# A fused trunk layer on one core: the first gates of the expert loop are read in parts, the first gathers are issued earlier

## The diff under test

SyncE reads the first group's gates in two parts: pieces 0 to 7 once they are written, during the rounds, and pieces 8 to 10 later. The last piece's share is copied by VectorE from the `piece` buffer. The first group's early activations are read during the rounds, too. The first two V tiles are loaded once pieces 0 to 10 are written. The first group's indices are made after the fifth choice of experts, and its first six gathers are issued in rounds 38 to 78. GpSimd's waits for the choices and the written pieces ahead of the loop are gone. In the first group VectorE takes slots 0 to 4 before it weights the first activations.

```diff
+OPEN = 8
+GATHER_AT = (38, 46, 54, 62, 70, 78)
...
+            def opening_weights(s0, s1):
+                src = gates.rearrange("s j (b i) t -> b j s (i t)", i=GROUP)[0]
+                sp.dma_start(g_in[:, 0, s0:s1].rearrange("p s i t -> p s (i t)"), src[:, s0:s1]).then_inc(s_gi[0], 16)
...
+            for i in range(2):
+                sp.wait_ge(s_gw[i], 16 * len(range(i, OPEN, 2)))
+            opening_weights(0, OPEN)
+            sp.wait_ge(s["chose"], NPT)
+            sp.wait_ge(s_eo[0], 16)
+            sp.dma_start(a_early[:, 0], early[0]).then_inc(s_er[0], 16)
             sp.wait_ge(s["elo"], 2 * NGR)
             load_u(Step(0), 0, 2)
-            early_blocks(NGR - 1, NGR)
             for i in range(2):
-                sp.wait_ge(s_gw[i], 16 * len(range(i, NG, 2)))
+                sp.wait_ge(s_gw[i], 16 * len(range(i, NG - 1, 2)))
+            opening_weights(OPEN, NG - 1)
             for e in range(2):
                 load_v(Step(0), e)
+            early_blocks(NGR - 1, NGR)
+            load_v(Step(0), 2)
+            sp.wait_ge(s_gw[1], 16 * len(range(1, NG, 2)))
             for i in range(2):
                 sp.wait_ge(s_eo[i], 16 * len(range(i, NGR, 2)))
             sp.wait_ge(s["sele"], NDT)
-            sp.wait_ge(s["chose"], NPT)
-            load_weights(Step(0), 0)
-            load_v(Step(0), 2)
...
+            def gather(table, par, u):
+                pool.indirect_dma_start(out=gath[:, u % GB, :], out_offset=None, in_=table,
+                                        in_offset=bass.IndirectOffsetOnAxis(ap=idx12[:, par, u:u + 1], axis=0)
+                                        ).then_inc(s_g[u % GB], 16)
...
+                if r in GATHER_AT:
+                    pool.wait_ge(s["idx"], 1)
+                    gather(a["peer_u"], 0, GATHER_AT.index(r))
...
-            pool.wait_ge(s["chose"], NPT)
-            for i in range(2):
-                pool.wait_ge(s_gw[i], 16 * len(range(i, NG, 2)))
...
-                for u in range(PER):
+                for u in range(GB if edge == "first" else 0, PER):
...
                 if q == PIECES - 1:
                     choose(CHOSEN[4])
-            dve.wait_ge(s["gmat"], ND // 4)
+                    indices(0, 0)
+            dve.wait_ge(s["gst"], ND // 4)
+            step(v.tensor_copy(g_in[:, 0, NG - 1], piece[:, (NG - 1) % 2, 0:GROUP]))
...
-                dve.wait_ge(s_gi[par], g(8, 16 - 8 * par))
+                dve.wait_ge(s_gi[par], g(8, 32 - 24 * par))
...
                 if edge == "first":
+                    slots(0, 1, 2, 3, 4)
                     weighted(g, par, 0)
                     dve.wait_ge(s["ulo"], 2)
                     u_low(g, par, 2)
                     weighted_low(g, 0)
                     v_low(g, 0)
-                    slots(0, 1, 2, 3, 4)
...
-            indices(0, 0)
             each_step(dve, dve_step)
```

More of the change, by code:

```diff
@@ L609, in pool_step @@
                             pool.sem_inc(s["group"], 1)
[L610 to L616, removed]
+                    pool.wait_ge(s["gd"], g(PER, u - GB + 1))
+                    if looped:
+                        pool.sem_inc(s["group"], 1)
+                    gather(table, par, u)
             each_step(pool, pool_step)
@@ L1819, in choose, with indices @@
                 dve.wait_ge(s["chose"], CHOSEN.index(t) + 1)
+            def indices(group, par):
+                v.tensor_copy(idx12[:, par].rearrange("p (b u) -> p b u", u=3), expert_all[:, group]).then_inc(s["idx"], 1)
             for t in CHOSEN[:4]:
@@ L1865, in v_low @@
                 v.tensor_tensor(v_lo[:, e % 2], v_slot(e), v_hi[:, e % 2].bitcast(F32), ALU.subtract).then_inc(s["vlo"], 1)
-            def indices(group, par):
-                v.tensor_copy(idx12[:, par].rearrange("p (b u) -> p b u", u=3), expert_all[:, group]).then_inc(s["idx"], 1)
             def slot_op(g, par, half, u):
```

## The computation

```python
def one_block(xb):
    q = (xb @ w_pq).reshape(PEER_BLOCK, PEER_HEADS, 2, D_KEY // 2)
    s = jnp.einsum('thpd,hpnd->thpn', q, sub_keys).astype(jnp.float32)
    s_top, i_top = lax.top_k(s, PEER_TOPK)
    cand = s_top[:, :, 0, :, None] + s_top[:, :, 1, None, :]
    cidx = i_top[:, :, 0, :, None] * N_KEYS + i_top[:, :, 1, None, :]
    ...
    f_s, f_pos = lax.top_k(cand, PEER_TOPK)
    e_idx = jnp.take_along_axis(cidx, f_pos, axis=-1)      # 128 experts of 16384 for each token
    g = jax.nn.softmax(f_s, axis=-1).astype(xb.dtype)
    act = jax.nn.gelu(jnp.einsum('thkd,td->thk', peer_u[e_idx], xb))
    return jnp.einsum('thk,thkd->td', g * act, peer_v[e_idx])
```

## The kernel as it stood

| | before |
|---|---|
| time, median of 3 runs | 1860.61 us |
| time of the profiled execution | 1860.38 us |
| its span | 1858.5 us |
| mean granted TensorE clock | 0.976 |
| TensorE busy | 1748.7 us (94%) |
| VectorE busy | 1414.3 us (76%) |
| ScalarE busy | 678.4 us (37%) |
| GpSimd busy | 823.2 us (44%) |
| moved by DMA | 459.42 MB, mean 247 GB/s |

### Its profile

The page is one execution under the profiler, slowest core; times in us unless marked ns, Lnnn a source line. Parts: engine busy times, 40 slices in busy tenths (PEclk is TensorE's granted clock), DMA queues, the critical chain, the costliest instruction groups (busy, mean ns, idle before and its releaser), DMA issues.

```text
span 1858.5 us, 28281 instructions
## 1 busy us (share of the span) xinstructions
PE 1748.7 (94%) x9464; PEld 1498.2 (81%) x9464; DVE 1414.3 (76%) x2770; ACT 678.4 (37%) x956; POOL 823.2 (44%) x629
## 2 busy tenths in 40 slices
PE   7799999999999989988699999999999999999995
PEld 1699763478599888887698898988989989899894
DVE  2622714443777999987599899898899999999997
ACT  1222233322321456677233333333333333333332
POOL 1113310011132457687565454554656555555564
PEclk9899989999999999999899999999999999999997
DMA  8121203321422343545999999999999999999992
GB/s 293 68 69 66 88 19 125 111 94 58 136 69 68 122 156 139 199 172 231 346 393 391 385 368 384 373 379 384 372 363 391 376 386 373 380 376 373 386 338 89
DMA packets 169557, 459.42 MB, mean 247 GB/s; under 512 B 14032, under 2 KB 71392, under 8 KB 167808
## 3 DMA queue, kind: packets, MB, share of 16 engines
q1 hardware_dynamic: 110384, 224.42, 34.6%
q0 software_dynamic: 57360, 208.72, 29.1%
q10 hardware_dynamic: 1728, 25.17, 3.2%
HBM read 423.31 MB, written 34.68 MB: 246 GB/s over the span
## 4 chain that ended last, share of the span: by engine, by line
PE 82%; DVE 9%; ACT 4%; DMA 3%; issue 1%; POOL 1%; ACTq 0%; SPq 0%; DVEq 0%; POOLq 0%
PE ps L632 81%; ACT piece L1115 3%; DMA g_in<-dense_gates 1%; DVE tmp L1485 0%; DMA consts_sb<-consts 0%; DMA gath<-peer_u,idx 0%; DVE stats L1970 0%; PE ps L880 0%; POOL e_lo L581 0%; DMA dense_gates<-piece 0%; DMA w_raw<-peer_uT 0%; DVE y_tok L1968 0%; DVE ps L1789 0%; DVE x0T L1464 0%; DVE hit L1799 0%
## 5 line engine op out<-in xcount | busy, mean ns | idle before, releaser
L632 PE MATMUL ps<-act_hi,w_hi 128*128 128x384 f32 (+1 forms) x1480 | 474.6, 321 | 29.9 <-DVE act_lo L1494 11.9
L632 PE MATMUL ps<-act_hi,w_lo 128*128 128x384 f32 (+1 forms) x1480 | 470.4, 318 | 0.0
L632 PE MATMUL ps<-act_lo,w_hi 128*128 128x384 f32 (+1 forms) x1480 | 469.7, 317 | 0.0
L614 POOL DMA_INDIRECT gath<-peer_v,idx x192 | 259.6, 1352 | 204.7 <-DVE f_full L1881 159.1
L614 POOL DMA_INDIRECT gath<-peer_u,idx x192 | 249.1, 1298 | 212.5 <-DVE act L1876 177.9
L632 PEld LDWEIGHTS ps<-act_hi,w_hi 128*128 128x128 f32 x1480 | 280.6, 190 | 35.8 <-issue 15.4
L632 PE MATMUL ps<-v_hi,ga_hi 128*128 128x512 f32 x768 | 299.6, 390 | 3.8 <-DVE v_lo L1865 3.8
L632 PE MATMUL ps<-v_hi,ga_lo 128*128 128x512 f32 x768 | 301.2, 392 | 0.0
L632 PE MATMUL ps<-v_lo,ga_hi 128*128 128x512 f32 x768 | 301.0, 392 | 0.0
L632 PEld LDWEIGHTS ps<-act_lo,w_hi 128*128 128x128 f32 x1480 | 280.6, 190 | 4.1
L632 PEld LDWEIGHTS ps<-act_hi,w_lo 128*128 128x128 f32 x1480 | 280.1, 189 | 0.0
(11 more groups left out here) (276 smaller groups left out, 2730.0 us busy)
## 6 DMA issues: line engine op xcount, KB each, us to landing
w_raw<-peer_uT SPq DMA_DIRECT2D x128, 512.0 KB, 7.1
v_raw<-peer_v SPq DMA_DIRECT2D x96, 512.0 KB, 9.0
w_raw<-ada SPq DMA_DIRECT2D x48, 512.0 KB, 3.4
dense_gates<-piece ACTq DMA_DIRECT2D x12, 2048.0 KB, 6.5
g_in<-dense_gates SPq DMA_DIRECT2D x32, 768.0 KB, 15.2
w_raw<-peer_v SPq DMA_DIRECT2D x32, 512.0 KB, 7.3
w_raw<-w_in SPq DMA_DIRECT2D x17, 512.0 KB, 3.2
w_raw<-w_pq SPq DMA_DIRECT2D x16, 512.0 KB, 3.5
```

The lines of the kernel that those rows point to most:

```text
L614: pool.indirect_dma_start(out=gath[:, u % GB, :], out_offset=None, in_=table, in_offset=bass.IndirectOffsetOnAxis(ap=idx12[:, par, u:u + 1 ...
L632: return nc.tensor.matmul(out, lhsT, rhs, start=start, stop=stop)
```

## A guess before measuring

TensorE was taken to set the end, if DMA keeps up. Stops of 11.3 + 3.8 us and 3 us of clock gave 18 us at most; less 2 and 2, 14 us: 1860.6 - 14 = 1846.6 us, range 1841.5 to 1852.

## On the chip

The kernel now needs 0.99% less time.

The changed kernel takes 1841.58 us (median of 4 runs, 1839.94 to 1842.06) against 1860.05 us before (4 runs, 1859.06 to 1863.5): 18.5 us less, ratio 0.9901, 95% interval 0.9889 to 0.9912. The profiled execution's span is 1840.1 us against 1858.5 us, mean granted TensorE clock 0.98 against 0.976.

What follows compares the result with a forecast made beforehand.

Steps and rivals of the forecast that it cites:

- The main cause: Around 880 to 920 us, taking away VectorE's wait for g_in removes TensorE's 11.3 us stop for the third block's w_lo.
- The second cause: With the seventh gather leaving near 885 us, most of TensorE's 3.8 us stop for the second block's v_lo goes.
- The clock term: TensorE restarts at half clock after a stop; two such spells fewer give back about 1.6 us each, together 3 us.
- 2 us off for the gathers among the rounds: Six gathers of about 1 us on GpSimd may each hold a round up by some tenths: 2 us deducted.
- 2 us off for a rest of the 3.8 us stop: Seven gathers and the group's loads share the DMA engines, so part of the third stop may remain: 2 us deducted.
- TensorE's stop for GpSimd's first low part: First of three stops around 880 to 920 us, expected to be kept at 3.1 us.
- The opposite case: Transfers hold the loop after the opening and six gathers each stall rounds 1.3 us: about 1868 us; chance of slower 0.02.

Runs made afterwards that it cites:

- the gates part alone: Changed kernel with the six gathers taken out of the rounds and VectorE's first slots back where they stood: 1848.4 us against 1859.0 us before.
- the gathers part alone: Changed kernel with gates read whole and V tiles loaded behind the last write, as before; early gathers and slots 0 to 4 first stay: 1852.63 us.

## Afterwards

### Why the prediction was right, and where its sum was off

The forecast was 1846.6 us in a range from 1841.5 to 1852. The measured 1841.58 us is inside by 0.08 us, two of the four runs (1839.94 and 1841.17 us) lie below the range, and the gain was 18.5 us where 14 were expected. The two main causes held. Both deductions from their sum were wrong, and one cost was missed.

- **The main cause held: VectorE waited for the first group's gates.** Before, VectorE stood idle for 24.7 us until all gates of the first group had landed, behind a write of the last piece of 6.33 us and a read of all twelve of 15.35 us. TensorE waited 11.3 us for the low part of the third expert block's weights, which VectorE had in its queue behind that. In the changed kernel this stop is gone. With the reads in parts, the copy and the early V tiles alone, and the gathers behind the rounds again, the kernel took 1848.4 us against 1859.0 us, and the stop of 11.3 us was gone. With all of the change but the copy, so that the last piece was read from DRAM again, 1.9 us of it came back.
- **The second cause held: VectorE's slots waited for the seventh gather.** Before, that gather left only after the first slot was used, and TensorE stopped for 3.8 us for a low part of V that VectorE made behind those slots. With the early gathers and the first slots alone the kernel took 1852.63 us (5 runs, 1845.06 to 1855.29), and this stop was gone while the long one stood at 9.4 us. With the gate reads alone it stood at 5.5 us.
- **The clock term held, in the two profiles.** Behind a stop TensorE had worked for some us at half clock (1.2 in place of 2.4 GHz), and the sum counted 3 us for two such spells that would go with their stops. They had lasted 3.4 us (behind the 11.3 us) and 3.0 us (behind the 3.8 us). Both are gone, which gives back half of 6.4 us, 3.2 us.
- **The step that failed: 2 us off for the gathers among the rounds.** It was argued that GpSimd idles only 0.36 us in two rounds, so that each gather would hold a round up. ScalarE's 96 copies of the rounds start from 725.8 to 877.5 us before (151.7 us) and from 724.6 to 876.7 us after (152.1 us): 0.4 us for all six, about 1 us each on GpSimd. With the gathers taken out of the rounds again these were 151.7 us. GpSimd works ahead and idles for want of a free one-hot buffer. Its waits for TensorE to free one fell from 12.2 to 7.0 us in the rounds, which is most of the 5.8 us that the six gathers took.
- **The second step that failed: 2 us off for a rest of the 3.8 us stop.** There was none. In the changed kernel TensorE is busy for all of 892.8 to 910 us.
- **A cost that was missed: the first slots slow GpSimd.** TensorE's stop for GpSimd's first low part was taken to stay at 3.1 us. It grew to 4.2 us, as the low part took 3.4 us with VectorE's slots beside it. With the slots held back until the low parts were done, these took 2.36 us each and the stop was 3.1 us again.

With the measured sizes: 11.3 + 3.8 + 3.2 - 1.1 = 17.2 us from 880 us on. The last round ended 0.8 us sooner in the profiled run: 1.2 us arose ahead of the rounds, less the 0.4 us in them. Together these are 18.0 us of the 18.4 us between the two spans. The 1.2 us is luck as far as the traces show: nothing was changed there, and the granted clock from 440 to 460 us was 0.84 in the profile before and 1.00 in the one after. The opposite case, a loop held by its transfers that waits the head start off, did not come: TensorE was busy for all of 370 us from 930 us on before, with the gates part alone, with the gathers part alone, and with both.

What stays open: how much the copy on chip is worth in time. The stop that came back without it was 1.9 us, and the times of that kernel spread from 1840.38 to 1848.71 us. Nor was the early load of the V tiles taken out by itself, or the order of the first slots.

### What to carry to other kernels

When a stage ends with a write to DRAM that the next one reads, ask which parts of it are ready earlier: here, with eight of twelve pieces read during the stage and the gathers and V tiles moved out of the way as well, a stop of 11.3 us was down to 1.9 us, and with the last piece copied on chip it was gone. An engine that idles a little in each turn can still hold short extra work for almost nothing (0.4 us for six gathers of about 1 us), if it idles because it is as far ahead as its buffers allow: look at how far ahead it is, not at its idle time per turn. Work moved into an idle gap of VectorE can slow GpSimd, so look at what GpSimd does in that gap.

### What the runs showed of the hardware

- VectorE's slots and GpSimd's low parts held each other up by whole instructions. In the changed kernel's timeline VectorE's third and fourth slot took 3.35 and 3.38 us in place of 1.22 us while GpSimd's low parts ran, and those took 3.35 and 3.39 us where they took 2.34 and 2.37 us in the kernel before:

```profile
879.40 1.22 DVE L1892 CUSTOM_DVE_ANT_0 gath<-gath,h_full 128x1024 f32<-128x1024 f32 x1
...
879.43 6.70 POOL L616 TENSOR_TENSOR w_lo<-w_raw,w_hi 128x1024 fp32r<-128x1024 f32 x2 [6.21 <-ACT w_hi L1129]
...
880.55 3.35 DVE L1892 CUSTOM_DVE_ANT_0 gath<-gath,h_half 128x1024 f32<-128x1024 f32 x1
...
883.83 3.38 DVE L1892 CUSTOM_DVE_ANT_0 gath<-gath,h_full 128x1024 f32<-128x1024 f32 x1
```

  The third slot grew by 2.13 us, about a whole low part, and the first low part by 1.0 us, about what was left of the second slot when it began. The Trainium skill says this in "SBUF — State Buffer", section "Who interferes with whom": a VectorE instruction with two SBUF inputs contends with a GpSimd instruction that reads SBUF, and the one that comes second waits. By that rule the trace agrees. With the slots held back until the low parts were done, the slots took 1.22 us and the low parts 2.34 and 2.39 us.
- The half-clock spell does not follow every stop. Behind a stop of 3.1 us the kernel before had the clock at 0.50 (884 to 887 us), and the kernel with the slots held back, behind a stop of 3.1 us too, had it at full:

```profile
883.00:885.00 2.00, 2.00 (x14) 2.00 (x13) 0.69 (x1) 0.00 (x0) 1.28 (x1) 1.00 0.87 354
```

  Stops of 1.2 and 1.9 us were followed by none. Nor was the spell always as long: behind the first stop it ended at 887.2 us in the changed kernel, and in the kernel without the copy it ended about 1 us later. So a clock term of about 1.6 us a stop is an expectation over runs, and single profiles differ by it.
